# A decoder step on eight cores: two buffers for sample states, the end of the rotation on Pool, and a later normalization of the embedding sums

## The diff under test

The sample states get two buffers, the second in memory that a scratch row of GLA held before; that row moves into the buffer of normalized outputs, and the sample's norm waits until the row is no longer read. The store and the reload of a buffer now belong to every second sequence. In attention the difference and the sum of the rotation, and the waits for a free staging buffer, go from VectorE to Pool; Pool's loads of token blocks and weights stand behind the first rotation of a chunk in its program. In the output stage the last three turned tiles are copied out of PSUM by VectorE instead of ScalarE. In the last stage VectorE sums a tile, normalizes the embedding sum of three tiles before, normalizes the tile, and then sums the embedding of two tiles before; ScalarE copies the turned tile and makes the next narrow copy behind the sigmoids, and Pool adds the third norm's bias first. The rest of the diff passes the two signals in place of one.

```diff
-            Sin = orow[0].bitcast(F32).rearrange("p (h v) -> p h v", h=4)
+            Sin = [orow[n][:, 0:2048].bitcast(F32).rearrange("p (h v) -> p h v", h=4) for n in (0, 4)]
-            sv = orow[4].bitcast(F32).rearrange("p (i n) -> p i n", i=2)
...
+                sv = onb[:].rearrange("p i n -> p (i n)").bitcast(F32).rearrange("p (i n) -> p i n", i=2)
...
@@ -428,17 +428,57 @@
             q.dma_start(out=oneh[:].rearrange("p a b -> p (a b)"), in_=oneh_d).then_inc(*amask_in.tick("all", 16))
             block(CHUNKS[1])
             q.dma_start(out=idb[:], in_=idf_d).then_inc(*idb_in.tick(0, 16))
-            for ck in CHUNKS[2:]:
-                block(ck)
-                if ck.n == 3:
-                    weights(1)
-                if ck.n == 9:
-                    pool.wait_ge(FULL, last_step(CHUNKS[7]))
-                    weights(0)
-                if ck.n == 13:
-
-                    pool.wait_ge(FULL, last_step(CHUNKS[11]))
-                    q.dma_start(out=wv.rearrange("p k n -> p (k n)"), in_=wv_d).then_inc(*gwv_in.tick(0, 16))
+            turn = [0]
+
+            def turned(key, n, outs):
+
+                t = rtmp[:, turn[0] % 2, :, 0:n]
+                turn[0] += 1
+                pool.wait_ge(DONE, key)
+                q.tensor_tensor(outs[0], t[:, 0], t[:, 3], op=ALU.subtract)
+                q.tensor_tensor(outs[1], t[:, 1], t[:, 2], op=ALU.add).then_inc(*rope_ok.tick(key))
...
+            for kind, ck, s in attention_order():
+                g, b = ck.g, ck.n % 2
+                if kind == "small":
...
+                elif kind == "step":
+                    key = ("st", ck.n, s)
+                    what, x = ck.steps[s]
+                    if what == "k":
+                        lo, hi = ck.blocks[x // 2]
+                        if out_k(ck, s):
+                            i = stage_free(key)
+                            turned(key, hi - lo, [stK[:, i, a, 0:hi - lo] for a in range(2)])
+                        else:
...
+                    if s == 0 and 1 <= ck.n < 15:
+                        block(CHUNKS[ck.n + 1])
+                        if ck.n + 1 == 3:
...
                     t4 = t
                 v.tensor_tensor(t4[:, 0:2], x, bc(cos), op=ALU.mult)
                 v.tensor_tensor(t4[:, 2:4], x, bc(sin), op=ALU.mult).then_inc(*PS.done(key))
-                dve.wait_ge(DONE, key)
-                v.tensor_tensor(outs[0], t[:, 0], t[:, 3], op=ALU.subtract)
-                v.tensor_tensor(outs[1], t[:, 1], t[:, 2], op=ALU.add).then_inc(*rope_ok.tick(key))
-
...
@@ -904,12 +927,14 @@
             q = sp.i
             over_att(sp)
             q.dma_start(out=ind[:], in_=ind_d).then_inc(*ind_in.tick(0, 16))
+            for b in range(2):
+                q.dma_start(out=Sin[b].rearrange("p h v -> p (h v)"), in_=st_d[b]).then_inc(*sin_in[b].tick(b, 16))
             for b in range(16):
-                if b:
-                    sp.wait_ge(gss_out, b - 1)
-                q.dma_start(out=Sin.rearrange("p h v -> p (h v)"), in_=st_d[b]).then_inc(*sin_in.tick(b, 16))
                 sp.wait_ge(DONE, ("skv", b, 1))
-                q.dma_start(out=gss_o[b], in_=Sin.rearrange("p h v -> p (h v)")).then_inc(*gss_out.tick(b, 16))
+                q.dma_start(out=gss_o[b], in_=Sin[b % 2].rearrange("p h v -> p (h v)")).then_inc(*gss_out[b % 2].tick(b, 16))
+                if b + 2 < 16:
+                    sp.wait_ge(gss_out[b % 2], b)
+                    q.dma_start(out=Sin[b % 2].rearrange("p h v -> p (h v)"), in_=st_d[b + 2]).then_inc(*sin_in[b % 2].tick(b + 2, 16))
             sp.wait_ge(DONE, ("kv", NTL - 1, 1))
...
+                    if h == 0 and i == "s":
+                        act.wait_ge(DONE, ("um1", F0 - 2))
...
             def sample_state(b):
-                act.wait_ge(sin_in, b)
+                act.wait_ge(sin_in[b % 2], b)
                 if b:
                     act.wait_ge(sq_read, b - 1)
-                a.copy(Sib, Sin).then_inc(*sib_ok.tick(b))
...
             act.wait_ge(cc_in, "all")
             half_width(NO - 2)
             up_taps(act, 0)
-            columns_of(NO - 3)
-            half_width(NO - 1)
             act.wait_ge(FULL, ("wo", NO - 1, 1))
             up_taps(act, 1)
-            columns_of(NO - 2)
+            half_width(NO - 1)
             up_taps(act, 2)
-            columns_of(NO - 1)
...
+                if m < 3:
+                    i = NO - 3 + m
+                    key = ("x1T", i)
+                    dve.wait_ge(FULL, key)
+                    v.tensor_copy(x1_cols(i), PS[key].bitcast(BF16).rearrange("p (k t) -> p k t", k=8)).then_inc(*PS.done(key))
...
-            for i in range(NDT + 2):
+            for i in range(NDT + 3):
+                if i >= 3:
+                    j = i - 3
+                    pool.wait_ge(ln_b, ("y", j)); pool.wait_ge(lnp3_in, 3)
+                    x = x1b(j)
+                    pool.i.tensor_tensor(x, x, lnpv[3], op=ALU.add).then_inc(*ln_ok.tick(("y", j)))
+                    if j + 2 < NDT:
+                        pt_load(j + 2)
                 if i < NDT:
                     pool.wait_ge(ln_b, ("x2", i))
                     x = x1b(i)
                     pool.i.tensor_tensor(x, x, lnpv[1], op=ALU.add).then_inc(*ln_ok.tick(("x2", i)))
-                if i >= 2:
-                    j = i - 2
-                    if j + 2 < NDT:
-                        pt_load(j + 2)
-                    pool.wait_ge(ln_b, ("y", j)); pool.wait_ge(lnp3_in, 3)
-                    x = x1b(j)
-                    pool.i.tensor_tensor(x, x, lnpv[3], op=ALU.add).then_inc(*ln_ok.tick(("y", j)))
...
@@ -2005,8 +2034,11 @@
             def down(i):
                 pe.wait_ge(DONE, ("u", NFC - 1, i // 4))
                 half(i, 0, PS.take(pe, ("dn", i, 0), (0, 1, 2)), 0, NFC)
-                turn(i - 2)
+                if i > 2:
+                    turn(i - 2)
                 half(i, 1, PS.take(pe, ("dn", i, 1), (0, 1, 2)), 0, NFC)
+                if i == 2:
+                    turn(i - 2)
...
+            columns_of(0)
+            half_width(1)
             for t in range(2, NDT + 2):
                 i = t - 2
-                columns_of(i)
-                if i + 1 < NDT:
-                    half_width(i + 1)
...
                         a.activation(psg[:, h, :], PS[key], AF.Sigmoid).then_inc(*PS.done(key))
+                    if i + 1 < NDT:
+                        columns_of(i + 1)
+                    if t < NDT:
+                        half_width(t)
                     deviation(act, "y", i, 128, st2[:, 1, :])
...
-            def second(i):
+            stx, sty = st2[:, 0, :], st2[:, 1, :]
+
+            def statistics(name, i, x, stat):
+                v.bn_stats(stat[:, 0:6], x[:, 0:512])
+                v.bn_stats(stat[:, 6:12], x[:, 512:1024]).then_inc(*bn_ok.tick((name, i)))
+                dve.wait_ge(bn_ok, (name, i))
+                v.bn_aggr(stat[:, 12:14], stat[:, 0:12]).then_inc(*mv_ok.tick((name, i)))
...
+            def normal(name, i, stat, g_row):
+                x = x1b(i)
+                dve.wait_ge(mv_ok, (name, i)); dve.wait_ge(rs_ok, (name, i))
+                v.tensor_scalar(x, x, stat[:, 12:13], stat[:, 14:15], op0=ALU.subtract, op1=ALU.mult).then_inc(*ln_a.tick((name, i)))
+                dve.wait_ge(ln_a, (name, i))
+                v.tensor_tensor(x, x, g_row, op=ALU.mult).then_inc(*ln_b.tick((name, i)))
...
-            second(0); second(1)
-            for i in range(2, NDT + 2):
+                statistics("y", i, x, sty)
+
+            dve.wait_ge(lnp3_in, 3)
+            for i in range(NDT + 3):
                 if i < NDT:
-                    second(i)
-                third(i - 2)
+                    sums(i)
+                if i >= 3:
+                    normal("y", i - 3, sty, lnpv[2])
+                if i < NDT:
+                    normal("x2", i, stx, lnpv[0])
+                if 2 <= i < NDT + 2:
+                    embedded(i - 2)
```

More of the change, by code:

```diff
@@ new lines, in turned, with stage_free @@
+            def turned(key, n, outs):
[4 more added lines that the diff above has]
+                q.tensor_tensor(outs[1], t[:, 1], t[:, 2], op=ALU.add).then_inc(*rope_ok.tick(key))
+            def stage_free(key):
+                n = KST[key]
+                if n >= 2:
+                    old = [k for k in KST if KST[k] == n - 2][0]
+                    pool.wait_ge(kout[n % 2], old); pool.wait_ge(kcast_ok, old)
+                return n % 2
@@ new lines, in pool_att @@
+            for kind, ck, s in attention_order():
+                g, b = ck.g, ck.n % 2
+                if kind == "small":
+                    key = ("small", g, s)
+                    if s < 2:
+                        i = stage_free(key)
+                        turned(key, 136, [stK[:, i, a, 0:136] for a in range(2)])
+                    elif s < 4:
+                        turned(key, 136, [QB[g][:, 2 * (s - 2) + a, :] for a in range(2)])
```

(65 more changed lines are left out.)

## What the kernel has to compute

```python
def trunk_layer(x, pe, pos, s0, ...):
    h = x @ w_in
    gq, gk, gv, gg, g_lr, dq, dk, dv, gate_a, gate_b = jnp.split(h, SPLIT_AT, axis=-1)
    o, S = gla_recurrence(gq, gk, gv, logd, s0)          # the samples start from a stored state and give a new one
    ...
    qs = [rope(dq[:, :, g], pos) for g in range(N_GROUPS)]   # x1*cos - x2*sin, x2*cos + x1*sin
    ks = [rope(dk[:, :, g], pos) for g in range(N_GROUPS)]
    yb = dilated_attention(qs, keys, vals, offs, q_block) @ w_br_dil
    m = jax.nn.sigmoid(gate_a) * ya + jax.nn.sigmoid(gate_b) * yb
    x = layer_norm(ALPHA * x + m @ w_out, ln1_g, ln1_b)
    f, conv_new = conv_ffn(x, conv_prev, w_up, conv_w, conv_b, w_down)
    x = layer_norm(ALPHA * x + f, ln2_g, ln2_b)
    x = layer_norm(ALPHA * x + jax.nn.sigmoid(x @ w_ple_gate) * (pe @ w_ple_proj), ln3_g, ln3_b)
```

## Where the time went without the edit

| what | value |
|---|---|
| time, median of 3 runs | 2265.93 us (2263.15 to 2269.44) |
| the profiled execution's own time | 2263.93 us |
| its span on the slowest core | 2262.9 us |
| TensorE busy | 2010.0 us, 89% |
| VectorE busy | 1338.0 us, 59% |
| ScalarE busy | 945.4 us, 42% |
| Pool busy | 222.5 us, 10% |
| attention, 24 to 607 us: TensorE busy | 482.7 of 583 us |
| first part of GLA, 618 to 1060 us: TensorE busy | 390.6 of 442 us |
| last stage, 2030 to 2232 us: TensorE busy | 183.5 of 202 us |

### Its profile

One profiled execution on the slowest core, in us unless ns is written; L12 is line 12 of the kernel. 1 busy time (PEld: TensorE's weight loads), 2 busy tenths in 40 slices (PEclk: granted clock), 3 DMA queues, 4 the chain that ended last, 5 costly groups with the idle time before them and its releaser, 6 DMA issues.

```text
span 2262.9 us, 45780 instructions; the slowest of 8 cores (2244.2 to 2262.9 us)
## 1 busy us (share of the span) xinstructions
PE 2010.0 (89%) x16675; PEld 1103.1 (49%) x16675; DVE 1338.0 (59%) x2492; ACT 945.4 (42%) x1770; POOL 222.5 (10%) x239
## 2 busy tenths in 40 slices
PE   3788888888688888899999899999789999999994
PEld 2555566555434444445666444444344444444441
DVE  2566678667545455555776443336766666567875
ACT  1334233223243444444766432224665555434343
POOL 1000000000100000000000000002400000023332
PEclk9989899899799999999999899999999999999997
DMA  8655723421496886776666251203645211332221
GB/s 148 122 119 102 156 57 79 92 58 24 83 149 136 157 166 144 138 159 144 122 123 123 82 89 34 37 14 119 178 91 97 49 33 34 68 94 76 80 70 49
DMA packets 70333, 220.27 MB, mean 97 GB/s; under 512 B 8674, under 2 KB 32098, under 8 KB 60900
## 3 DMA queue, kind: packets, MB, share of 16 engines
q0 software_dynamic: 34304, 137.75, 36.0%
q1 hardware_dynamic: 35812, 79.61, 10.5%
HBM read 315.36 MB, written 39.70 MB: 157 GB/s over the span
## 4 chain that ended last, share of the span: by engine, by line
PE 58%; DVE 14%; DMA 10%; issue 10%; ACT 6%; POOL 1%; DVEq 1%; ACTq 0%; SPq 0%; POOLq 0%
PE ps L1830 13%; PE ps L940 12%; PE ps L1543 9%; PE ps L514 4%; PE ps L507 4%; PE ps L1531 3%; DMA gss<-sb_onT 3%; DMA sb_onT<-st 2%; DVE sb_rtmp L702 2%; ACT sb_P L652 2%; DMA scr_x<-sb_xr 2%; DVE sb_rtmp L703 2%; PE ps L525 1%; DMA kvk<-sb_stK 1%; PE ps L536 1%
## 5 line engine op out<-in xcount | busy, mean ns | idle before, releaser
L1830 PE MATMUL ps<-sb_xT,sb_r 128*128 128x512 bf16 x1280 | 279.5, 379 | 0.0
L507 PE MATMUL ps<-sb_xa,sb_aw 128*128 128x256 bf16 (+1 forms) x2048 | 229.1, 270 | 34.6 <-DMA sb_xa<-xa 23.3
L940 PE MATMUL ps<-sb_r,sb_xT 128*128 128x512 bf16 x1008 | 237.8, 388 | 4.2 <-DVE sb_khat L1381 4.2
L507 PEld LDWEIGHTS ps<-sb_xa,sb_aw 128*128 128x128 bf16 x2048 | 188.7, 99 | 71.7 <-issue 42.8
L1830 PEld LDWEIGHTS ps<-sb_xT,sb_r 128*128 128x128 bf16 x1280 | 124.4, 98 | 146.3
L514 PE MATMUL ps<-sb_aw,sb_xa 128*128 128x512 bf16 x576 | 138.1, 383 | 26.5 <-DVE sb_rtmp L703 26.4
L940 PEld LDWEIGHTS ps<-sb_r,sb_xT 128*128 128x128 bf16 x1008 | 99.3, 100 | 123.4 <-issue 18.3
L702 DVE TENSOR_TENSOR sb_rtmp<-ps,sb_tab 128x512 f32<-128x512 f32 (+1 forms) x128 | 83.5, 653 | 100.1 <-PE ps L507 76.9
L1352 DVE CAST sb_vb<-ps 128x512 bf16<-128x512 f32 x64 | 44.3, 691 | 160.8 <-PE ps L940 160.8
L1912 DVE SCALAR_TENSOR_TENSOR sb_cacc<-sb_attnT,sb_cw,sb_cacc 128x512 f32<-128x512 f32 x88 | 66.1, 752 | 107.9 <-ACT sb_cacc L1881 107.8
L1543 PE MATMUL ps<-sb_xT,sb_wm 128*128 128x512 bf16 x512 | 120.9, 379 | 0.0
(11 more groups left out here) (302 smaller groups left out, 3704.7 us busy)
## 6 DMA issues: line engine op xcount, KB each, us to landing
sb_xT<-xg POOLq DMA_DIRECT2D x16, 1024.0 KB, 15.2
sb_kvKA<-ka POOLq DMA_DIRECT2D x16, 1024.0 KB, 10.4
sb_kvVA<-va POOLq DMA_DIRECT2D x16, 1024.0 KB, 15.8
sb_xa<-xa POOLq DMA_DIRECT2D x8, 1280.0 KB, 12.3
sb_kvKB<-kb POOLq DMA_DIRECT2D x16, 640.0 KB, 19.3
sb_kvVB<-vb POOLq DMA_DIRECT2D x16, 640.0 KB, 21.7
sb_r<-wu POOLq DMA_DIRECT2D x20, 512.0 KB, 5.2
sb_aw<-wdil POOLq DMA_DIRECT2D x9, 1024.0 KB, 26.0
```

The source lines that it names most:

```text
L507: ins = t_.matmul(ps[:, a * 256:a * 256 + n], w[0][:, k, (2 * qd + a) * 128:(2 * qd + a + 1) * 128], src(k), start=k == 0, stop=k == 7)
L940: ins = t_.matmul(ps[:, 0:512], x_of(i, k), w(k), start=k == 0, stop=k == 7)
L1830: ins = t_.matmul(ps[:, 0:n], w[:, f % 2, k, col:col + 128], xcols(k, c)[:, 0:n], start=k == 0, stop=k == 7)
```

## Forecast, written ahead of the run

TensorE, busy 89% of the span, was taken as the bound, so only its idle waits could be won back: 17 + 24 + 15 + 2 = 58 us, 2265.9 - 58 = 2208 us, range 2188 to 2238.

## Timing with the edit

New time over old: 0.9859, so faster.

| what | before | after |
|---|---|---|
| time, median (us) | 2267.68 (4 runs, beside the changed kernel) | 2235.24 |
| ratio to before, 95% interval | | 0.9859 (0.9834 to 0.9884) |
| span of the profiled execution, slowest core (us) | 2262.9 (core 7) | 2231.2 (core 3) |
| attention (us) | 594.9 | 594.6 |
| GLA (us) | 651.0 | 627.0 |

The kernel became 32 us faster (2267.68 less 2235.24, and the ratio gives the same); 58 us were forecast. In some executions a die runs at a lower granted clock and takes longer (one of the four before, 2497.86 us, and one of the four after, 2255.40 us, with 0.94 to 0.95 on cores 4 to 7): the medians in this document count them, the ratios and their intervals leave them out.

What follows compares the result with a forecast made beforehand.

Steps and rivals of the forecast that it cites:

- the second buffer for sample states: Sample states: two turns for store and reload instead of one, winning back all of TensorE's 24.9 us wait, counted as 24 us.
- The step on attention: Attention: rotation's last two operations on Pool let VectorE drain projection banks faster; about 22 us back, some 5 lost, net 17.
- The smaller part of that step: Attention: Pool's longer pair adds about 0.4 us to each of the scores' 13 waits for values, some 5 us lost.
- The step on the last stage: Last stage: transposed tile copied ahead of the deviation that waits for VectorE; 15 of the gate projection's 20.2 us wait back.
- VectorE's copies of the last output tiles: Output stage: copying the last output tiles on VectorE was worth about 2 us.
- The forecast's way to be slower: Attention: Pool pair up to 4.7 us, 128 pairs 600 us, scores wait every chunk, kernel about 2290 us; slower had chance 0.06.
- the three large steps: Attention 17 us, sample states 24 us and last stage 15 us of the forecast gain.

## Looking back

### Why the kernel became faster, and by half of the forecast

**The main cause is the second buffer for sample states.** Before the change one buffer was stored and reloaded between two sequences, and TensorE waited for ScalarE's cast of the state, 12.3 us on one core and up to 26.2 us on another, 21.4 us in the mean. With the second buffer alone the recurrent stage took 629.1 us against 651.0 us before, mean of the cores, and with the whole change 627.0 us; the wait has no line left in either trace. The forecast took back all of the slowest core's wait as 24 us, and the stage gave 24.0 in the mean; the mechanism is shown, the fit to the tenth is chance, as with the second buffer the stage took between 627.0 and 629.3 us in four runs. On the slowest core it gave more: that stage spread over 641.2 to 655.9 us by core before, as the wait differed between cores, and over 624.4 to 630.7 us after. So the spans of the slowest cores differ by 31.7 us and the means of the stages by 28.3.

**The step on attention failed: 17 us were forecast, 0.3 came.** The forecast read TensorE's 26.5 us of waiting for VectorE at the projection banks as caused by the difference and the sum that VectorE made between two banks. With those two on Pool, the waits for a staging buffer with them, and the rest as before, the kernel took 1.0013 times the time of before (0.9995 to 1.0030). Two things were misread. The many short waits (27 of about half a microsecond in the later half, 14.8 us) are the time of the two products themselves: they free the bank, 1.29 us after they begin, and a bank is needed again before that; they measure 15.1 us with the change. And the long waits (8.3 and 9.5 us) came from stores of keys that had not landed and kept their staging buffers. Moving the instruction that waits moved the wait: VectorE had stood 23.2 us for three stores, now Pool stood 22.3 us for two, ScalarE's cast behind Pool, and TensorE's scores and one projection behind ScalarE, 12.7 and 9.4 us. With four staging buffers in place of two, attention fell from 594.6 to 578.8 us. So the wait for a free buffer was the price, and moving it to another engine did not lower it. The smaller part of that step, that Pool's longer pair would lengthen the scores' other waits by 0.4 us, fits: without the longest they go from 1.7 us each (20.7 us in 12) to 2.2 (23.9 us in 11).

**The step on the last stage was right in mechanism and missed what the new order brought along: 15 us were forecast, 2.5 came.** TensorE's wait for the copy of the turned tile is gone, and a tile takes 14.38 us instead of 15.19, some 0.8 us in each of eleven tiles between start and tail. But in the rewritten loop VectorE waits for the third norm's rows ahead of its first sum, where it had waited ahead of the first norm that uses them. Their load landed late, TensorE's first turn came 41.1 us into the stage instead of 28.7, and the last tile's product ended only 1.0 us earlier than before (244.8 against 245.8 us). With that one wait moved back the last stage took 280.4 us against 292.7 on the same cores. So the forecast's mechanism was worth about 15 us, and the misplaced wait cost about 12 of it. The later load of the embedding input, the largest new wait by its total (16.2 us), cost little: with the load started early as well the stage fell by 3.2 us more, and the same matmuls then waited 10.5 us for VectorE, which as far as that trace shows bounds the last tiles. The new order has one more side effect: VectorE is busy for 232.1 us of the stage instead of 201.8, since the second norm's product now runs beside Pool's addition of the third norm's bias and takes 2.84 us in the mean of 17 tiles instead of 1.23. No run shows what that cost.

**VectorE's copies of the last output tiles** out of PSUM were forecast to win 2 us; output product and up-projection together fell by 1.1 us, well inside their spread over the cores (418.7 to 425.4 us before). So their worth is not shown.

**The forecast's way to be slower** was a Pool whose cost is mostly per instruction. It is not: 128, 256 and 1024 columns took 0.455, 0.73 and 2.35 us, and a pair 1.46 us, not 1.2 and far from 4.7. (The 2290 us forecast for that case do not follow from its 600 us of Pool; nothing here tests them.)

The time of 2235 us lies inside the range that was forecast, 2188 to 2238 us, 3 us below its upper end. As two of the three large steps fell short by 16.7 and 12.5 us, that is owed to the width of the range and not to those steps.

What stays open is whether four staging buffers would have given the same 16 us with the rotation left on VectorE, which no run tried, and why those stores took so long to land.

### What to carry to other kernels

Before an instruction is moved off an engine to shorten a wait, find which instruction gives the signal that ends the wait: here the bank was freed by the product ahead of those that moved, and the long waits by a store that had not landed. A wait inside a chain of engines can move along with the instruction that carries it: here the move to another engine won 0.3 us, and more of the buffers that were waited for won 15.8. When a loop is rewritten, look at each wait in its old place: one wait hoisted to the loop's head cost about 12 of 15 us, while a wait that occurred four times, and was larger in total, cost 3.

### What the runs showed of the hardware that was not expected

Pool's sums, at the three widths seen, fit a fixed part and a part per column: from 0.455 us for 128 columns, 0.73 for 256 and 2.35 for 1024, about 2.1 ns per column and 0.19 us besides, as an estimate from these rows. VectorE's two took 0.42 us each at 256 columns. The Trainium skill's page "GPSIMD Engine Reference" (Engine selection) gives elementwise work with two inputs about twice VectorE's time; the trace has 1.7 times at 256 columns and 1.9 at 1024 (2.35 against 1.23 us).

VectorE waited for Pool where both read two operands from SBUF. In the changed kernel's last stage, timelines of VectorE and of Pool, core 3:

```profile
2160.58 1.23 DVE L2129 TENSOR_TENSOR sb_r<-sb_r,sb_lnp 128x1024 f32<-128x1024 f32 x1
2161.72 0.81 DVE L2127 TENSOR_SCALAR sb_r<-sb_r,sb_st 128x1024 f32<-128x1024 f32 x1
2162.63 3.18 DVE L2129 TENSOR_TENSOR sb_r<-sb_r,sb_smp 128x1024 f32<-128x1024 f32 x1
2165.74 1.27 DVE L2148 TENSOR_TENSOR sb_xT<-ps,sb_xT 128x512 f32<-128x512 f32 x2
```

```profile
2161.95 2.78 POOL L1979 TENSOR_TENSOR sb_r<-sb_r,sb_lnp 128x1024 f32<-128x1024 f32 x1 [8.06 <-DVE sb_r L2129]
2165.97 2.34 POOL L1985 TENSOR_TENSOR sb_r<-sb_r,sb_smp 128x1024 f32<-128x1024 f32 x1 [0.73 <-DVE sb_r L2129]
```

A product of this shape takes 1.23 us alone (first line) and 3.18 us beside Pool, and it ends 1.08 us after Pool does (2164.73): as an explanation read from these times, it was held until Pool had finished. The two products that read PSUM and one operand from SBUF run at 0.64 us each beside Pool (from 2165.74 us). The Trainium skill's page "SBUF — State Buffer" (Who interferes with whom) says that a VectorE instruction with two SBUF inputs contends with a GpSimd instruction that reads SBUF, and that the one that issues first makes the other block; the trace agrees. In attention the two hardly met: only 6 of VectorE's 96 masks, which read two SBUF operands, ran beside a sum of Pool's, and the mean mask took 0.694 us after and 0.692 us before.
